# The up-projection of a ConvGLU block: other PSUM banks, later transposes, scaling on ScalarE, fewer weight splits on GpSimd

## The edit

- The subtraction of weight tiles is dealt out anew: up to the out-projection as before; in the up-projection GpSimd has the first tile of each odd unit, five in all, and VectorE the other 17; in the down-projection VectorE has all 11 (GpSimd had five of them).
- The multiplication by `rstd2` into `u_sb` goes from VectorE to ScalarE, with three `u_sb` buffers in place of two.
- The transposes `("uT", u)` come two units after their unit, not one, and the `UP` items of later units are no longer urgent for VectorE.
- Banks have roles: 0 to 2 for the units, 3 to 5 for the transposes, 6 and 7 for the down-projection.
- `rstd2` is worked out with one Newton step in another form, the first half of its sums ahead.

```diff
@@ -99,11 +99,10 @@
         ORDER += [("pv", _h - 3)]
 ORDER += [("probT", AH - 2), ("pv", AH - 4), ("probT", AH - 1), ("pv", AH - 3), ("pv", AH - 2), ("pv", AH - 1), ("atT",),
           ("GA", 1, 1), ("BA", 0), ("BM", 1), ("mrgT", 0), ("BA", 1), ("OUT", 0, 0), ("mrgT", 1), ("OUT", 1, 0),
-          ("OUT", 0, 1), ("x2T", 0), ("OUT", 1, 1), ("x2T", 1), ("UP", 0, 0), ("UP", 1, 0), ("UP", 0, 1), ("UP", 1, 1),
-          ("uT", 0)]
+          ("OUT", 0, 1), ("x2T", 0), ("OUT", 1, 1), ("x2T", 1), ("UP", 0, 0), ("UP", 1, 0), ("UP", 0, 1), ("UP", 1, 1)]
 for _u in range(2, NU):
-    ORDER += [("UP", _u, 0), ("UP", _u, 1), ("uT", _u - 1)]
-ORDER += [("DN", 0), ("uT", NU - 1)] + [("DN", _c) for _c in range(1, NU)]
+    ORDER += [("UP", _u, 0), ("UP", _u, 1), ("uT", _u - 2)]
+ORDER += [("DN", 0), ("uT", NU - 2), ("DN", 1), ("uT", NU - 1)] + [("DN", _c) for _c in range(2, NU)]
 
 
 def loads_of(item):
@@ -161,12 +160,12 @@
 
 BY_POOL = [n for n, load in enumerate(LOADS) if 4 < n < len(LOADS) - 2 and (
     load != ("O", 0, 1) if n < LOAD_AT[("GM", 0, 0)] else
-    load == ("UP", 1, 0) or n % 2 == 0 and load != ("UP", 0, 0))]
+    n % 2 == 0 if n < LOAD_AT[("UP", 0, 0)] else
+    load[0] == "UP" and load[2] == 0 and load[1] % 2 == 1)]
 BY_VECTOR = [n for n in range(len(LOADS)) if n not in BY_POOL]
 
 URGENT_ACT = {"hmT", "mrgT", "atT", "gates_if"} | {("kv", i) for i in range(4, 8)}
 URGENT_DVE = {"hmT", "mrgT", "atT", "x2T", ("OUT", 1, 1), ("UP", 1, 0), ("UP", 0, 1)}
-URGENT_DVE |= {("UP", u, half) for u in range(2, NU) for half in range(2)}
 
 
 def before_urgent(at, urgent):
@@ -239,17 +238,21 @@
         elif name == "pv":
             if item[1] == 0:
                 use(("attn",), 7)
-        elif name in ("GA", "GM", "OUT", "UP") and item[2]:
+        elif name == "UP":
+            if item[2] == 0:
+                use(item[:2], item[1] % 3)
+        elif name == "uT":
+            use(item, 3 + item[1] % 3)
+        elif name in ("GA", "GM", "OUT") and item[2]:
             del under_way[item[:2]]
         elif name == "DN":
             if item[1] == 0:
                 for n in range(2):
-                    under_way[("DN", n)] = next_bank(8)
-                    use(("DN", n), under_way[("DN", n)])
+                    use(("DN", n), 6 + n)
         elif done:
 
             use(item[:2], next_bank(8 if attended else 7))
-            if name in ("GA", "GM", "OUT", "UP"):
+            if name in ("GA", "GM", "OUT"):
                 under_way[item[:2]] = at[item[:2]][0]
         else:
             use(item, 4 + turn % 3)
@@ -313,7 +316,7 @@
         kT_hi = place("kT_hi", [P, 4, WIN], F32R, at_x + SLOT)
         va = place("va", [P, NT, BW], F32, at_a + SLOT)
         act_hl = place("act_hl", [P, NF, 2, OWN], F32R, at_a)
-        u_sb = place("u_sb", [NQ, 2, BW], F32, at_a + NF * 2 * OWN * 4)
+        at_u = at_a + NF * 2 * OWN * 4
 
         at_m = region(max(SLOT + NT * MH * (MD + 1) * 4, SLOT + 8 * TR))
         kmT = place("kmT", [P, MH, WIN], F32, at_m)
@@ -334,6 +337,7 @@
         cacc = place("cacc", [P, 2, WIN], F32, at_r + 2 * WIN * 4)
 
         at_p = region(4 * WIN * 4)
+        u_sb = [place(f"u_sb{i}", [NQ, BW], F32, a) for i, a in enumerate((at_u, at_u + BW * 4, at_r + D * 4))]
         prob = place("prob", [NQ, 4, WIN], F32, at_p)
         x2, gF = place("x2", [NQ, D], F32, at_p), place("gF", [OWN, D], F32, at_p + D * 4)
         probT = small("probT", [P, 3, NT, NQ])
@@ -804,9 +808,17 @@
                                            accum_out=nrm[0:NQ, 0, n:n + 1]).then_inc(x2_sq, 1)
                 if item == ("UP", 0, 0):
                     act.wait_ge(ss2_ready, 1)
-                    act.activation(nrm[0:NQ, 1, 0:1], nrm[0:NQ, 0, 2:3], ACT.Sqrt, scale=1.0 / D,
-                                   bias=eps[0:NQ, :]).then_inc(root_ready, 1)
+                    act.activation(nrm[0:NQ, 1, 0:1], nrm[0:NQ, 0, 1:2], ACT.Sqrt, scale=1.0 / D,
+                                   bias=nrm[0:NQ, 0, 2:3]).then_inc(root_ready, 1)
                     act.activation(dummy[:, 0:1], eps[:, :], ACT.Silu)
+                if name == "UP" and item[2]:
+                    u = item[1]
+                    wait_full(act, tag)
+                    if u == 0:
+                        act.wait_ge(rstd2_ready, 1)
+                    if u >= 3:
+                        wait_full(act, ("uT", u - 3))
+                    act.activation(u_sb[u % 3][:, :], B(tag)[0:NQ, :], ACT.Copy, scale=rstd2).then_inc(freesem(tag), 1)
                 if name == "uT":
 
                     u = item[1]
@@ -1209,18 +1221,18 @@
                     dve.nop().then_inc(freesem(tag), 1)
                 if item == ("UP", 0, 0):
 
+                    sums, mean, minus_half = nrm[0:NQ, 0, 0:2], nrm[0:NQ, 0, 2:3], nrm[0:NQ, 0, 3:4]
+                    dve.wait_ge(x2_sq, 1)
+                    link(dve.tensor_scalar(mean, sums[:, 0:1], 1.0 / D, EPS, ALU.mult, ALU.add))
+                    link(dve.tensor_scalar(minus_half, sums[:, 0:1], -0.5 / D, -0.5 * EPS, ALU.mult, ALU.add))
                     dve.wait_ge(x2_sq, 2)
-                    dve.tensor_tensor(nrm[0:NQ, 0, 2:3], nrm[0:NQ, 0, 0:1], nrm[0:NQ, 0, 1:2], ALU.add).then_inc(ss2_ready, 1)
+                    y, t, v = (nrm[0:NQ, 7, i:i + 1] for i in range(3))
+                    dve.tensor_scalar(v, sums[:, 1:2], -0.5 / D, minus_half, ALU.mult, ALU.add).then_inc(ss2_ready, 1)
                     dve.wait_ge(ss2_ready, 1)
-                    newton(nrm[0:NQ, 7, 0:1], rstd2, nrm[0:NQ, 7, 1:2], nrm[0:NQ, 0, 2:3], nrm[0:NQ, 1, 0:1], 2).then_inc(
-                        rstd2_ready, 1)
-                    dve.wait_ge(rstd2_ready, 1)
-                if name == "UP" and item[2]:
-                    u = item[1]
-                    wait_full(dve, tag)
-                    if u >= 2:
-                        wait_full(dve, ("uT", u - 2))
-                    dve.tensor_scalar(u_sb[:, u % 2, :], B(tag)[0:NQ, :], rstd2, None, ALU.mult).then_inc(freesem(tag), 1)
+                    dve.wait_ge(root_ready, 2)
+                    link(dve.reciprocal(y, nrm[0:NQ, 1, 0:1]))
+                    link(dve.tensor_scalar(t, y, y, v, ALU.mult, ALU.mult))
+                    dve.tensor_scalar(rstd2, t, 1.5, y, ALU.add, ALU.mult).then_inc(rstd2_ready, 1)
                 late = glu_late(item)
                 if 0 <= late - 1 < NU:
 
@@ -1528,7 +1540,7 @@
                                                            pe.wait_ge(h2_lo_ready, half + 1)))
                 if name == "uT":
                     wait_freed(pe, ("UP", item[1]))
-                    transposes(tag, u_sb[:, item[1] % 2, :], NQ)
+                    transposes(tag, u_sb[item[1] % 3], NQ)
                 if name == "DN":
 
                     c = item[1]
```

## The program it belongs to

```python
def reference(x, ...):
    h = rms_norm(x, norm_mix_g)
    proj = h @ w_in                                  # (512, 1024) @ (1024, 5640)
    ...                                              # attention branch, mLSTM branch, gates
    x = x + merged @ w_out
    h2 = rms_norm(x, norm_ffn_g)
    u = causal_dwconv(h2 @ w_up, conv_ffn)           # w_up (1024, 5632), 3 taps over the positions
    gate, up = jnp.split(u, 2, axis=-1)
    x = x + (jax.nn.silu(gate) * up) @ w_down        # w_down (2816, 1024)
    return rms_norm(x, norm_final_g)
```

## Where the time went without the edit

| | |
|---|---|
| time, median of 3 runs | 338.87 us (338.04 to 340.52) |
| the profiled execution | 334.99 us, span 333.2 us on core 4 (cores 325.7 to 333.2) |
| busy over the span | PE 85%, VectorE 73%, ScalarE 59%, GpSimd 56% |
| busy from 220 to 266 us | PE 39.27, VectorE 42.30, ScalarE 34.35, GpSimd 40.85 of 46 us |
| busy from 266 to 300 us | PE 26.72, VectorE 31.78, ScalarE 22.99, GpSimd 34.00 of 34 us |
| busy from 300 to 318 us | PE 15.59, VectorE 16.60, ScalarE 12.57, GpSimd 18.00 of 18 us |

### Profiler output for the unedited kernel

The page is one execution under the profiler, slowest core; times in us unless marked ns, Lnnn a source line. Parts: engine busy times, 40 slices in busy tenths (PEclk is TensorE's granted clock), DMA queues, the critical chain, the costliest instruction groups (busy, mean ns, idle before and its releaser), DMA issues.

```text
span 333.2 us, 4616 instructions; the slowest of 8 cores (325.7 to 333.2 us)
## 1 busy us (share of the span) xinstructions
PE 284.4 (85%) x1337; PEld 197.8 (59%) x1337; DVE 243.2 (73%) x368; ACT 197.9 (59%) x278; POOL 188.3 (56%) x51
## 2 busy tenths in 40 slices
PE   4899899359999399999999999994999899939860
PEld 4677777257688278686555756552565555528640
DVE  0867588889879772276634437777999999999884
ACT  1562972655454580255777556765987776758523
POOL 1000084361199028040654538794999999999923
PEclk9999999959999979999999999999899999969997
DMA  6999630590723300694999969999899999960001
GB/s 137 341 334 323 226 125 2 191 311 3 284 95 126 126 2 1 214 353 153 354 321 340 338 193 294 337 338 341 288 320 316 320 347 318 313 234 1 0 0 31
DMA packets 11446, 72.40 MB, mean 217 GB/s; under 512 B 1557, under 2 KB 1685, under 8 KB 3231
## 3 DMA queue, kind: packets, MB, share of 16 engines
q1 hardware_dynamic: 10991, 72.01, 64.9%
q10 hardware_dynamic: 432, 0.11, 0.3%
HBM read 71.59 MB, written 0.26 MB: 216 GB/s over the span
## 4 chain that ended last, share of the span: by engine, by line
PE 33%; DVE 27%; issue 16%; ACT 12%; DMA 7%; SPq 2%; POOLq 1%; DVEq 0%; ACTq 0%; POOL 0%
DVE w_lo L530 11%; DMA x_own<-x_own 7%; DVE cv L1235 5%; PE ps L1324 5%; PE ps L1325 5%; PE ps L1329 5%; ACT w_hi L635 5%; PE ps L1294 4%; PE ps L1295 4%; PE ps L1296 4%; DVE rows L984 2%; ACT cv L818 2%; DVE rows L958 2%; DVE nrm L1213 1%; ACT xt L658 1%
## 5 line engine op out<-in xcount | busy, mean ns | idle before, releaser
L530 POOL TENSOR_TENSOR w_lo<-w_slot,w_hi 128x2048 fp32r<-128x2048 f32 x32 | 177.9, 5585 | 92.3 <-ACT w_hi L635 92.3
L635 ACT ACTIVATE w_hi<-w_slot 128x2048 fp32r<-128x2048 f32 x62 | 116.5, 1916 | 17.1 <-PE ps L1296 7.9
L530 DVE TENSOR_TENSOR w_lo<-w_slot,w_hi 128x2048 fp32r<-128x2048 f32 x30 | 96.0, 3205 | 9.1 <-ACT w_hi L635 7.2
L1324 PE MATMUL ps<-w_hi,h_hi 128*66 128x512 f32 x136 | 55.1, 405 | 4.1 <-POOL w_lo L530 4.1
L1325 PE MATMUL ps<-w_lo,h_hi 128*66 128x512 f32 x136 | 54.3, 399 | 0.0
L1329 PE MATMUL ps<-w_hi,h_lo 128*66 128x512 f32 x136 | 37.1, 394 | 0.0
L1324 PEld LDWEIGHTS ps<-w_hi,h_hi 128*66 128x66 f32 x136 | 18.9, 139 | 16.6 <-issue 5.8
L1294 PE MATMUL ps<-hT_hi,w_hi 128*128 128x512 f32 x64 | 26.2, 410 | 1.3 <-ACT vm L681 1.3
L1329 PEld LDWEIGHTS ps<-w_hi,h_lo 128*66 128x66 f32 x136 | 18.5, 137 | 12.7 <-issue 0.2
L1325 PEld LDWEIGHTS ps<-w_lo,h_hi 128*66 128x66 f32 x136 | 19.0, 140 | 11.6 <-issue 0.6
L1295 PE MATMUL ps<-hT_lo,w_hi 128*128 128x512 f32 x64 | 25.8, 403 | 0.0
(11 more groups left out here) (271 smaller groups left out, 468.2 us busy)
## 6 DMA issues: line engine op xcount, KB each, us to landing
w_slot<-w SPq DMA_DIRECT2D x62, 1024.0 KB, 8.7
xt<-x_tok SPq DMA_DIRECT2D x1, 2048.0 KB, 21.4
x_win<-xT SPq DMA_DIRECT2D x4, 256.0 KB, 6.7
w_slot<-w SPq DMA_DIRECT2D x4, 256.0 KB, 7.0
x_win<-xT SPq DMA_DIRECT2D x1, 1024.0 KB, 11.1
wif<-w_if SPq DMA_DIRECT2D x1, 272.0 KB, 11.4
x_own<-x_own SPq DMA_DIRECT2D x1, 264.0 KB
x<-x_own SPq DMA_DIRECT2D x1, 264.0 KB
```

What stands on the lines that cost most here:

```text
L530: eng.tensor_tensor(lo(n), raw(n), hi(n).bitcast(F32), ALU.subtract).then_inc(done, 1)
L635: act.activation(hi(n), raw(n), ACT.Copy).then_inc(hi_ready, 1)
L1324: pe.matmul(dst, hi(k), wh[:, k, :], start=first and k == 0, stop=False)
```

## Forecast, written ahead of the run

The prediction took VectorE to set the pace from 220 us to the down-projection's end; 3 us net off its work plus 3.5 us of idle time made 6.5 us faster, 332.5 us, range 327 to 337.5.

## Measured

New time over old: 1.0188, so slower.

The changed kernel took 343.84 us (median of 5 runs, 342.58 to 346.54) against 338.87 us before: 1.9% slower, ratio 1.0188 with a 95% interval of 1.0118 to 1.0259.

The account below looks back on a forecast made before the run.

Parts of the forecast that it names:

- VectorE's busy time shrinks by about 3 us net: VectorE from 220 us on: scalings lost 7.4 us, tiny sum 3.5, against 8 for added subtractions, net 3 us.
- I had allowed 8: VectorE from 220 us on: 27 subtractions for 66 us in place of 16 for some 58 us.
- the reason I gave, that GpSimd has no tile then: Tiny sum ahead of the root, held 4.55 us by GpSimd's tile, should pass quickly: 3 to 4 us gained.
- the way to the slower side that I named: Subtractions on VectorE stay at 3.0 us, not 2.25: about 347 us; slower by over 1% had chance 0.10.
- 7.4 us for the scalings: VectorE from 220 us on loses 11 scalings at 0.67 us net each, 7.4 us.
- 3.5 for the early norm: The tiny sum ahead of the root no longer waits for GpSimd: 3 to 4 us, entered as 3.5.
- half of the 7 us in which VectorE stood idle, 3.5 us more: TensorE's two long waits go, so engines wait less for one another: 3.5 us of VectorE's idle time won.
- The two slow each other: VectorE and GpSimd subtracting side by side: VectorE's takes 3.52 us beside GpSimd, 2.28 us with GpSimd idle.
- Neither the loads nor ScalarE became the limit: Loads ended well ahead of use and ScalarE has 11 us in 46 to spare, so neither should limit.

## Afterwards

### Why the prediction was wrong

The forecast was 332.5 us, 6.5 us faster; the kernel became 5.0 us slower (343.84 against 338.87 us). The main cause is the new dealing of the weight subtractions. With the list of urgent items that belongs to it, but without the rest of the change, it lengthens the stretch from VectorE's first merge of the attention branch to its first use of the finished down-projection from 126.2 to 136.0 us (time 351.62 us, ratio 1.0284); the changed kernel with only the old dealing put back takes 339.54 us, the same as before within the interval (ratio 1.0023, 0.9976 to 1.0070). Most of the loss sits in two tiles at the start of the up-projection: with the second tile of unit 0 and the first of unit 2 given back to GpSimd the changed kernel takes 341.76 us, ratio 1.0018.

**The step that VectorE's busy time shrinks by about 3 us net held.** On core 0 VectorE is busy for 111.55 us of 127.3 from the merge on before, and for 107.96 of 131.3 after, 3.6 us less. Its subtractions take 8.0 us more (68.9 to 76.9 us; I had allowed 8), the scalings are gone, and the sum ahead of the norm's root, blocked for 4.55 us before, takes 0.14. That sum did not need the reason I gave, that GpSimd has no tile then: in the changed kernel with the old dealing GpSimd works on a tile at that time, and the sum, now an operation on one column and constants, takes 0.14 us all the same. In the later units, which are all alike, one subtraction takes 2.25 us, as forecast, so the way to the slower side that I named, subtractions of 3.0 us, is not what happened; that its price of 347 us lies near the measured time is chance.

**The step that failed is the gains: 7.4 us for the scalings, 3.5 for the early norm and "half of the 7 us in which VectorE stood idle, 3.5 us more", 14.4 in all against 8 for the dealing.** Measured, the dealing lengthens the stretch by 9.8 us, near what I had allowed, but the rest of the change gives only 5.3 us beside it (136.0 to 130.7 us), and with the old dealing it gives nothing (127.3 against 126.2 us). The idle time did not shrink: on core 0 VectorE stands idle for 23.3 us of the stretch after and 15.7 before. Of the 7.6 us more, 3.6 lie in the first 29.3 us, while the out-projection and the first units run (10.7 against 7.1), and two waits for ScalarE's part of the convolution, 4.4 and 2.6 us, are new behind that. Another 6.3 us of waiting were hidden before, in the records of two operations that waited for GpSimd within 31 us of the merge (4.4 us in the tiny sum, 1.9 in a subtraction of 4.16 us). Freed of that, VectorE made no more subtractions in the first 29.3 us than before, four, since by its list a subtraction comes only between items that are not urgent. The norm's factor is ready 4.4 us earlier, but by then VectorE owes the two tiles that GpSimd did in this part before, 4.5 us, while GpSimd waits 12 us for its next one. They come late, with four subtractions in a row behind the norm and five between the taps of the first and of the third unit (two before), and TensorE waits for VectorE's subtractions, 6.3 us in four waits, in place of the two waits of 4.6 and 5.3 us that the change removed.

**"The two slow each other" was the wrong reading of a right number.** The subtraction of 3.52 us beside GpSimd, against 2.28 alone, is not a slower one: it is one of 2.2 us that waits its turn. The chain of work that ended last and GpSimd's timeline of the changed kernel, core 0, show it to within 0.2 us (start and length):

```profile
227.19 2.10 DVE w_lo L534
229.39 6.73 DVE w_lo L534
```

```profile
227.57 6.38 POOL L534 TENSOR_TENSOR w_lo<-w_slot,w_hi 128x2048 fp32r<-128x2048 f32 x1 [12.09 <-ACT w_hi L639]
```

GpSimd's tile is issued at 227.57 and ends at 233.95. VectorE's running subtraction began at 227.19 and is done some 2.2 us later, so about 4.6 us of that are left for GpSimd, its time alone (4.63 in this run where no subtraction of VectorE was under way when it began). VectorE's next subtraction starts at 229.39 and ends at 236.12, 2.17 us after GpSimd is done. One of them works, the other stands. The taps, which read PSUM, took 1.81 us beside GpSimd and without it. The Trainium skill says the same in "SBUF — State Buffer", section "SBUF: two separate sides": VectorE and GpSimd share a port pair under an exclusive lock, held for a whole instruction, by a VectorE operation with two SBUF inputs among others. The trace agrees, with 6.73 us for a subtraction of 2.2.

Read this way the numbers fall into place. A tile on each engine costs 4.63 + 2.2 = 6.8 us of turns, close to the 6.6 us of a unit before, whatever else VectorE does meanwhile. The turns set the pace of these units, not VectorE's own work as the forecast had it. So taking the 0.67 us scaling off VectorE gives nothing there: with the old dealing in the changed kernel the unit stays at 6.65 us and the subtraction's record grows to 4.2. With both tiles on VectorE a unit is 2 x 2.25 + 2.4 for taps and gate = 6.9 us, slower than 6.6, and with the scaling left on VectorE 7.54. The term of 7.4 us for 11 scalings was real only beside the new dealing, and the new dealing cost more than that.

**What the transposes' order gives back.** The transposes two units later and the fixed banks took away TensorE's two long waits. They made another: a unit's transposes wait for a bank that VectorE frees only after the gate of three units earlier, 13.0 us on core 0 in the changed kernel, 5.0 of it at once, and 12.9 us in the kernel with only the old dealing put back, against 9.9 us for the two waits that went. All of TensorE's waits in the stretch sum to 16.4 us before, 21.3 in the changed kernel and 17.0 with only the old dealing put back (core 0). This fits that the rest of the change, taken with the old dealing, is neutral (ratio 1.0023); no run takes the order, the banks and the scaling apart there. After the wait of 5.0 us TensorE's granted clock falls to the lower of its two levels (1.2 in place of 2.4 GHz; 0.75 on average from 262 to 275 us on core 0), and its products come every 0.43 us in place of 0.23 for some 4 us. But the kernel before has such drops behind its own two waits (0.77 from 224 to 239 us, 0.88 from 274 to 299), and over the whole stretch the granted clock of core 0 is 0.93 before and 0.95 after, so the clock does not make the loss.

**What was right beside that.** The down-projection gained: from the last up-projection product to VectorE's first use of the result it is 28.7 us after and 32.9 before (core 0). With GpSimd given five tiles of the down-projection again the changed kernel takes 352.92 us. But beside the old dealing of the up-projection, leaving the down-projection to VectorE brings only 0.6 us (stretch 126.7 against 127.3). Neither the loads nor ScalarE became the limit: on the slowest core no wait of ScalarE in this part is put down to a load, and none of TensorE to ScalarE.

### What to carry to other kernels

Where two engines take turns on something shared, a longer record of one of them is waiting, not work: compare start and end with the other engine's records before a sum is made of durations, since work that is taken off an engine during the other's turn buys nothing. Split work should go to the second engine where the first is held back by its own order, as in the first units here (two early tiles won 3.5 us of the stretch), and not where the first is busy with that work anyway (five late tiles lost 7.7 us). And a sum of busy time says little until the idle time is asked for as well: the tiles that VectorE got were cheap, but it could not begin them while it was idle.

### What the runs showed of the hardware

- One 128x2048 float32 subtraction takes 2.2 us on VectorE and 4.63 us on GpSimd, and the two do not overlap: 6.73 us for VectorE's where it began just behind GpSimd's. VectorE's operations on PSUM go on beside GpSimd (1.81 us for eight taps either way).
- This reaches tiny operations: before the change a sum of two 66x1 SBUF columns stood 4.55 us until GpSimd's tile was done; the same kind of operation on two columns took 0.16 us in that kernel where GpSimd stood idle (core 0). Operations on one 66x1 column with constants or columns as scalars do not wait: they took 0.14 to 0.27 us while GpSimd worked on a tile, in the changed kernel with the old dealing.
